# Attention of a hybrid encoder's first layer: one pair of PSUM banks for the scores in place of two, two banks for the tile sums, three for the transposes

## The chip, the cores and the metric

The kernel runs on the 8 cores of one Trainium2 chip as one program. Each core takes its own branch by a number that the host gives it; six cores do work, and no core waits for another. The metric is the device time in microseconds (us) of the slowest core, as the median of several runs. Engines are called by their names or by the profile's letters: PE is TensorE (PEld its weight loads), DVE is VectorE, ACT is ScalarE, POOL is GpSimd, SP is SyncE, which issues nearly all DMAs.

## The reference

Two layers of a streaming encoder work on 1024 prompt tokens and on 64 sample tokens with a past of 2048. In each layer a normed projection gives attention queries, keys, values and gate, an indexer's queries and keys, and the inputs of a retention branch. What matters here is the attention: for each query the indexer chooses 256 keys, and eight heads of 64 columns (two key groups) attend to these.

```
score = where(admissible, sum_h relu(q_idx . k_idx) * w_idx, -inf)
_, idx = top_k(score, k_sel)
logits = where(sel_ok, q . k[idx] * ATTN_SCALE, NEG_INF)
out = softmax(logits) . v[idx]
mixed = concat(out * silu(gate), retention * silu(gate_r))
h = h + mixed @ w_out;  h = h + sigmoid(rms_norm(h) @ ple_gate) * (p @ ple_proj)
```

The kernel does not gather. It turns the chosen set into a bias of 0 or a large negative number for every key, adds that to dense logits, and multiplies all keys. All large products are made of three products of 16-bit halves (high with high, high with low, low with high).

## The kernel before

**Who does what.** `ROLES` gives core 0 the tiles 0 to 7 (128 prompt tokens each) in layer 0 and tile 7 alone in layer 1; cores 1, 4, 5 and 6 have fewer tiles in layer 0, core 2 has the sample. A tile t sees (t + 1) x 128 keys.

**Stages of a layer.** Keys and values of all tiles; indexer, search of the threshold and the other projections; retention; and the attention stage with the output projection, which the change touches. Each is a block of its own: all engines meet at its end. `deferred` is true in layer 0 on every core but the sample's: the embedding gate is then computed only in layer 1, and the hidden state and the embedding product of each tile go to DRAM (`h_spill`, `p_spill`).

**The attention stage.** One Python list, `order`, is written out once, and every engine's program walks through it and picks its own part; so each engine's order is fixed, and the engines meet only at semaphores. Tiles come in the order 0, 7, 6, 5, 4, 3, 2, 1 (`ORDER`), each with eight heads; `g` counts heads over all tiles (0 to 63), so tile 7 is heads 8 to 15, tile 6 heads 16 to 23, tile 3 heads 40 to 47, tile 1 heads 56 to 63. For one head:

- `QK`: PE multiplies query and keys into a pair of banks of 1024 columns (`products`, line 3131). DVE adds the bias, scales, writes the logits to SBUF and takes the maximum in one instruction (`maxima`, line 3018); its second row, DVE_READ_ACCUMULATOR2, ends the read, and with it the pair of banks is free. ACT takes the exponential in place (`exps`, line 2937).
- `P`: PE transposes the probabilities of up to four blocks of 128 keys into one bank (`transposed`, line 3142). ACT writes the high half (line 2974), DVE the low half (line 3095), which frees the bank. Tiles 4 to 7 have two such groups a head, the others one.
- `V`: PE multiplies the halves with the values (`values`, line 3158), adding into one bank per tile (use "o").

After a tile's last head DVE reads that bank, divides by the sums and multiplies by the gate (`mixed`, lines 3048 and 3053). The first `V` of the next tile waits for the first of these if it writes to the same bank.

`QK` of head g+3 stands right behind the last `P` of head g (`open_head`), and `P` runs two groups ahead of `V`: for each group m the list has `P` of m+2, possibly `QK`, `V` of m, and then a filler for the previous tiles. Fillers (`WIDE`, `NARROW`) are the transposes of the mixed tile (MT) and of the normed hidden state (T0, T1), all line 3187, the output projection in quarters (line 381), and the embedding products pp0 and pp1 (line 3193), whose results ACT copies (line 2959). DVE frees the banks of MT, T0 and T1 in line 400 and those of the output projection in line 3067. Between these, `select_at` puts seven steps of selection for the next tile (lines 1180 to 1194) on DVE ahead of that tile's first head, and weights for layer 1 are split (lines 353, 360, 367, 369) as they come. The tail does what is left for the last tile, and also two projections for the next stage (`gate_ahead`, banks 5 and 6).

**Banks.** A `Ring` hands out banks in turn, and each use waits until the one that had the same bank before has been read:

```
OB = Ring(bank[0:1], ring_sems[0:1])          # tile sums: bank 0
BB = Ring(bank[1:2], ring_sems[1:2])          # MT, projections, pp: bank 1
LB = Ring(bank[0:1], ring_sems[6:7])          # tail, in turn with BB: bank 0
_, rT, rS = rings()   # rT: banks 2, 3;  rS: pairs 4-5 and 6-7
```

`rT` serves `P`, and in layer 0 also T0 and T1, and the tail's MT. `rS` serves the scores. PE's wait before a use is `if b.n: pe.wait_ge(b.freed, b.n)`, where b.n counts the earlier uses of the same bank.

Of the kernel before, what the change touches and what calls it, by code (L numbers as in the profile page):

```python
# [112 lines left out]
def build(nc, I, O):  # L113
# [3 lines left out]
    with ExitStack() as shared:  # L117
# [25 lines left out]
        def roles(n):  # L143

            core, tiles, own = ROLES[n]
            with nc.If_eq(role.val, core):
                program(nc, I, O, core, tiles, own, PS, lasting, sets, (q_spill, g_spill, h_spill, p_spill))
            if n + 1 < len(ROLES):
                with nc.Else():
                    roles(n + 1)  # L150
                    nc.sync.sem_clear(range(lasting["s_const"].num, lasting["s_const"].num + 1))
            nc.end_ifs()
# [4 lines left out]
def program(nc, I, O, core, tiles, own_last, PS, lasting, sets, spills):  # L157
# [4 lines left out]
    bank = [PS[:, 512 * i:512 * i + 512] for i in range(8)]  # L162
# [34 lines left out]
    with ExitStack() as ctx:  # L197
# [36 lines left out]
        def rings():  # L234
            return (Ring(bank[0:2], ring_sems[0:2]), Ring(bank[2:4], ring_sems[2:4]),
                    Ring([PS[:, 2048:3072], PS[:, 3072:4096]], ring_sems[4:6]))
# [16 lines left out]
        def use_set(which):  # L253

            S = sets[which].__getitem__
            return S, [(S(f"filled{i}"), S(f"freed{i}")) for i in range(8)], [S(f"s_stage{i}") for i in range(5) if f"s_stage{i}" in sets[which]]
# [25 lines left out]
        def first_use(which, i):  # L282

            return Use(sets[which][f"filled{i}"], sets[which][f"freed{i}"], 0, bank[i])
# [91 lines left out]
        def projection(layer, b, t, c, r, ks=range(KT)):  # L376

            w, here, slot = KVI if c == 0 else 512, slice(column(t), column(t) + r), weight(layer, c)
            for k in ks:
                for x, y in ((0, 0), (0, 1), (1, 0)):  # L380
                    last = nc.tensor.matmul(b.ap[0:r, 0:w], H16[:, x, k, here], slot[:, y, k, 0:w],  # L381
                                            start=k == 0 and x + y == 0, stop=k == KT - 1 and x == 1)
            return last
# [34 lines left out]
        for layer in range(DEPTH):  # L418
# [7 lines left out]
            deferred = layer == 0 and not sampled  # L426
# [4 lines left out]
            n_own = len(own)  # L431
# [11 lines left out]
            if not gated:  # L443
                S, ring_sems, s_stage = use_set(0)
# [16 lines left out]
                rA, rT = Ring(bank[0:2], ring_sems[0:2]), Ring(bank[2:5], ring_sems[2:5])  # L461
                LAG = 2
                use = {}
# [300 lines left out]
            else:  # L764

                S, ring_sems, s_stage = use_set(0)
# [19 lines left out]
                rA, rT, rG = Ring(bank[1:2], ring_sems[1:2]), Ring(bank[2:5], ring_sems[2:5]), Ring(bank[5:8], ring_sems[5:8])  # L786
                use = {}
# [410 lines left out]
            if solo:  # L1198
                t, last_tile = own[0], n_all - 1
                B, sems_b, _ = use_set(1)  # L1200
# [80 lines left out]
                for name in names:  # L1281
                    for q in range(2 if name == "rk1" else 0, 4):
                        atom(("PJ", name, q))
                    i = int(name[2:] or 0)
# [85 lines left out]
                rA, rT = Ring(bank[0:2], sems_b[0:2]), Ring(bank[2:4], sems_b[2:4])  # L1370
# [3 lines left out]
                use, decays = {"iq": rA.next(), "aq": rA.next()}, {}  # L1374
# [548 lines left out]
            S, ring_sems, s_stage = use_set(1)  # L1923
# [15 lines left out]
            rA, rT = Ring(bank[0:1], ring_sems[0:1]), Ring(bank[1:2], ring_sems[1:2])  # L1939
            rS = Ring([PS[:, 1024 * j:1024 * j + 1024] for j in range(1, 4)], ring_sems[2:5])  # L1940
            use = {}
# [180 lines left out]
            S, ring_sems, s_stage = use_set(2)  # L2122
# [20 lines left out]
            rA, rT, _ = rings()  # L2143
            use = {}
# [184 lines left out]
            S, ring_sems, s_stage = use_set(1)  # L2329
# [13 lines left out]
            rA, rT, _ = rings()  # L2343
            rS = Ring(bank[4:8], ring_sems[4:8])
            use = {}
# [302 lines left out]
            S, ring_sems, s_stage = use_set(2)  # L2648
# [6 lines left out]
            marks5, prefix5 = Q5[10].bitcast(bf16), Q5[11].bitcast(f16)  # L2655
            PP = Q5[15]
            load_piece, high, low, low_pool, split_to, n_pieces = splitter(layer, loads[4], Q5[12:15] + [U[:, 12288 + 512 * j:12800 + 512 * j] for j in range(2)], shared_from=0, every=1 if deferred else 2)
            OB = Ring(bank[0:1], ring_sems[0:1])
            BB = Ring(bank[1:2], ring_sems[1:2])
            LB = Ring(bank[0:1], ring_sems[6:7])  # L2660
            _, rT, rS = rings()

            PAIRS = HEADS // 2
            turns5 = PAIRS if sampled else HEADS
# [102 lines left out]
            for m, (g, n) in enumerate(pairs):  # L2767
# [24 lines left out]
                i, h = work[g]  # L2792
# [24 lines left out]
            use = {}  # L2817
            in_tail = 0
            for turn in order:
# [5 lines left out]
                elif kind == "V" and turn[2] == 0 and work[turn[1]][1] == 0:  # L2825
                    use["o", work[turn[1]][0]] = OB.next()
                elif kind == "P" or kind in ("MT", "T0", "T1") and turn[1] == n_own - 1:
# [16 lines left out]
            with nc.Block() as block:  # L2844
# [267 lines left out]
                def _(pe):  # L3112
# [91 lines left out]
                    def gate_ahead(j):  # L3204

                        t = tiles[gate_order[0]]
                        for i in range(2):
                            filled, freed = rS.sems[i]
                            pe.wait_ge(freed, (rS.count - i + 1) // 2)
                        for name in ("T0", "T1"):  # L3210
                            w = use[name, ORDER.index(t)]
                            pe.wait_ge(w.freed, w.n + 1)
                        for split, count in split_to(KT * (2 + j)):
                            pe.wait_ge(S(split), count)
                        b = first_use(0, 5 + j)
                        projection(layer, b, t, 10 + j, P).then_inc(b.filled, 1)

                    for what in order:
                        if what[0] == "QK":
                            products(what[1])  # L3220
                        elif what[0][:-1] == "ahead":
                            gate_ahead(int(what[0][-1]))
                        elif what[0] == "P":
                            transposed(*what[1:])
                        elif what[0] == "V":
                            values(*what[1:])
                        elif what[0] not in ("EXP", "MIX", "SEL", "W", "NORM", "TAKE", "PIN"):
                            part(*what)
# [85 lines left out]
```

## Time and profile before

| | us |
|---|---|
| median of 3 runs | 1079.76 |
| lowest, highest | 1077.5, 1108.81 |
| the profiled execution | 1074.94 |
| its span on core 0, first to last instruction | 1073.1 |

The numbers further on come from the one profiled execution; a position such as 532.28 is in us from the start of core 0's span. A row of the timeline gives start, duration, engine, line, operation and operands, how many instructions were merged (x4), and in brackets how long the engine sat idle before it and what ended that. Gaps under 0.15 us are not shown as idle. In the rows of waits the engine that waited stands left and the one that ended it right.

### The profile page before, as it was taken

The numbers are of one execution on the slowest core, as the hardware profiler recorded it, in microseconds if no ns is written. First come the engines' busy times: TensorE is split into PE (matmuls) and PEld (weight loads), VectorE is DVE, ScalarE is ACT, GpSimd is POOL, SyncE is SP. The second block draws the span as 40 slices with busy tenths as digits, with TensorE's granted clock in tenths as the row PEclk, the third lists the DMA queues.
The fourth block names the chain that finished last, engine by engine and source line by source line (L and its number), as shares of the span: only waits on it lengthen the run. The fifth ranks groups of instructions, "written<-read, shape, count | busy, mean of one in ns | idle before, by whom it ended". The sixth has DMA issues, their size and how long they took to land. (4 is left out here: it accounts for less than half of the span.)

```text
span 1073.1 us, 16377 instructions; the slowest of 8 cores (35.6 to 1073.1 us)
## 1 busy us (share of the span) xinstructions
PE 932.5 (87%) x5844; PEld 517.6 (48%) x5844; DVE 732.1 (68%) x1478; ACT 548.2 (51%) x1039; POOL 420.4 (39%) x573
## 2 busy tenths in 40 slices
PE   4869987999999999958888878997999979997985
PEld 3534433444455555535655545543555534443552
DVE  3765877686988878757888786524565757658552
ACT  4735755974134333337656665413343446784651
POOL 1850002631444444325323332102433537888290
PEclk9999998999999999978999999999999999998999
DMA  6522102331000001024323332206443222432120
GB/s 215 161 66 89 60 14 91 131 138 60 10 20 11 21 11 60 1 68 158 98 78 108 119 122 60 90 40 195 153 162 102 71 81 79 129 107 99 45 95 23
DMA packets 52826, 92.28 MB, mean 86 GB/s; under 512 B 8448, under 2 KB 18176, under 8 KB 52736
## 3 DMA queue, kind: packets, MB, share of 16 engines
q1 hardware_dynamic: 52320, 91.06, 25.8%
q8 instruction: 48, 0.79, 0.3%
q14 instruction: 42, 0.34, 0.1%
q10 hardware_dynamic: 416, 0.09, 0.0%
HBM read 74.35 MB, written 16.78 MB: 85 GB/s over the span
## 5 line engine op out<-in xcount | busy, mean ns | idle before, releaser
L381 PE MATMUL PS<-W,H 128*128 128x512 f16 (+1 forms) x2304 | 510.2, 377 | 18.4 <-DVE U L2271 9.3
L381 PEld LDWEIGHTS PS<-W,H 128*128 128x128 f16 x2304 | 224.0, 99 | 260.7 <-DVE U L2271 11.2
L1766 PE MATMUL PS<-W,H 128*128 128x512 f16 x552 | 127.2, 386 | 4.5 <-DVE H L400 2.7
L367 POOL TENSOR_SCALAR U<-U,cols 128x512 f32<-128x512 f32 (+1 forms) x84 | 75.7, 902 | 128.4 <-ACT W L353 127.1
L353 ACT ACTIVATE W<-U,cols 128x512 f16<-128x512 f32 (+1 forms) x168 | 113.9, 707 | 15.7 <-DMA U<-w_chunks 11.0
L369 POOL TENSOR_TENSOR W<-U,W 128x512 f16<-128x512 f32 x88 | 109.8, 1248 | 7.3
L1156 DVE TENSOR_SCALAR_CACHE_REDUCE KIT<-SC,cand,rank 128x384 bf16<-128x384 f32 (+1 forms) x124 | 107.8, 870 | 3.1
L1766 PEld LDWEIGHTS PS<-W,H 128*128 128x128 f16 x552 | 54.2, 99 | 69.7 <-issue 7.0
L360 DVE SCALAR_TENSOR_TENSOR W<-U,cols,W 128x512 f16<-128x512 f32 (+1 forms) x88 | 77.0, 892 | 8.3 <-ACT W L353 7.6
L3095 DVE SCALAR_TENSOR_TENSOR U<-PS,U 128x512 f16<-128x512 f32 (+3 forms) x96 | 52.8, 553 | 40.9 <-ACT U L2974 40.5
L2974 ACT ACTIVATE U<-PS 128x512 f16<-128x512 f32 (+3 forms) x96 | 46.2, 488 | 57.1 <-PE PS L3142 56.8
L1083 ACT ACTIVATE KIT<-SC,st 128x896 bf16<-128x896 f32 (+3 forms) x62 | 67.5, 1089 | 5.8 <-POOL st L1094 3.5
L3142 PE MATMUL PS<-ident,KIT 128*128 128x128 f32 x288 | 49.4, 281 | 16.8 <-DVE U L3095 13.0
L400 DVE SCALAR_TENSOR_TENSOR H<-PS,H 128x512 f16<-128x512 f32 x68 | 45.0, 684 | 13.1 <-ACT H L394 13.0
L2466 POOL TENSOR_TENSOR U<-U,cosT 128x1024 f32<-128x1024 f32 x8 | 18.8, 2355 | 89.3 <-DVE U L2512 89.3
L3158 PE MATMUL PS<-V,U 128*128 128x64 f16 x864 | 41.5, 194 | 12.1 <-DVE U L3048 12.1
L2937 ACT ACTIVATE KIT<-KIT,st 128x128 f32<-128x128 f32 (+7 forms) x64 | 49.3, 770 | 3.1 <-DVE st L3026 2.9
L3142 PEld LDWEIGHTS PS<-ident,KIT 128*128 128x128 f32 x288 | 35.3, 142 | 31.4 <-issue 13.1
L3018 DVE CUSTOM_DVE_ANT_0 KIT<-PS,SC 128x128 f32<-128x128 f32 (+7 forms) x64 | 47.9, 749 | 2.6 <-PE PS L3131 2.5
L3158 PEld LDWEIGHTS PS<-V,U 128*128 128x128 f16 x864 | 37.9, 99 | 21.5 <-DVE U L3048 14.2
L2427 ACT ACTIVATE U<-PS 128x512 f32<-128x512 f32 x8 | 4.8, 598 | 84.0 <-PE PS L381 84.0
L2247 POOL TENSOR_SCALAR st<-st 128x8 f32<-128x8 f32 x8 | 1.6, 199 | 117.6 <-DVE st L2267 117.6
(288 smaller groups left out, 1495.3 us busy)
## 6 DMA issues: line engine op xcount, KB each, us to landing
U<-w_chunks SPq DMA_DIRECT2D x176, 256.0 KB, 3.2
U<-x_prompt SPq DMA_DIRECT2D x16, 512.0 KB, 4.6
p_spill<-U SPq DMA_DIRECT2D x8, 512.0 KB, 4.8
h_spill<-U SPq DMA_DIRECT2D x8, 512.0 KB, 2.7
U<-h_spill SPq DMA_DIRECT2D x8, 512.0 KB, 4.6
KIT<-p_spill SPq DMA_DIRECT2D x8, 512.0 KB, 5.6
U<-w_kvi SPq DMA_DIRECT2D x16, 164.0 KB, 4.2
q_spill<-U SPq DMA_DIRECT2D x8, 256.0 KB, 3.5
```

The costliest lines, as they stand in the source:

```text
L353: nc.scalar.activation(hi, stage, ACT.Copy, scale=gain).then_inc(S("whi"), 1)
L360: nc.vector.scalar_tensor_tensor(lo, stage, gain, hi, ALU.mult, ALU.subtract).then_inc(S("wlo"), 1)
L367: nc.gpsimd.tensor_scalar(stage, stage, gain, 0.0, ALU.mult, ALU.add).then_inc(S("wscaled"), 1)
L369: nc.gpsimd.tensor_tensor(lo, stage, hi, ALU.subtract).then_inc(S("wlo_pool"), 1)
L381: last = nc.tensor.matmul(b.ap[0:r, 0:w], H16[:, x, k, here], slot[:, y, k, 0:w], start=k == 0 and x + y == 0, stop=k == KT - 1 and x == 1)
L1083: nc.scalar.activation(SIGNS[:, 0:length(t)], source(k), ACT.Sign, bias=bound(k), accum_out=tally(k)).then_inc(S("tally"), 1)
L1156: nc.vector.tensor_scalar(MARKS[:, 0:length(t)], tile_scores(j), cand[:, j:j + 1].bitcast(f32), rank[:, j:j + 1], ALU.is_ge, ALU.add, accu ...
L1766: last = nc.tensor.matmul(b.ap, H16[:, x, k, here], slot[:, y, k, :], start=starts and k == ks[0] and x + y == 0, stop=stops and k == ks[- ...
L2937: nc.scalar.activation(lg, lg, ACT.Exp, bias=NM[:, g % 4:g % 4 + 1], accum_out=DEN[:, 8 * (i % 2) + h:8 * (i % 2) + h + 1]).then_inc(S("pr ...
L3095: nc.vector.scalar_tensor_tensor(lo, src, P_SCALE, hi, ALU.mult, ALU.subtract).then_inc(b.freed, 1)
L3142: last = nc.tensor.transpose(b.ap[0:k, j * P:j * P + P], logits(g)[:, kt * P:kt * P + k], ident[:])
L3158: last = nc.tensor.matmul(o.ap[:, out], PT[m % 3][0:k, 512 * x + j * P:512 * x + j * P + P], V16[0:k, kt, y, at], start=kt == 0 and x + y ...
```

## The change

In layer 0 on every core but the sample's, the tile sums alternate over banks 0 and 6, the transposes turn over banks 2, 3 and 7, and the scores have banks 4 and 5 alone. Layer 1 and the sample's core keep the old rings. `gate_ahead`, which writes to banks 5 and 6, now waits for the last use of the one pair and for the last tile sum.

```diff
--- before.py
+++ after.py
@@ -2655,10 +2655,15 @@
             marks5, prefix5 = Q5[10].bitcast(bf16), Q5[11].bitcast(f16)
             PP = Q5[15]
             load_piece, high, low, low_pool, split_to, n_pieces = splitter(layer, loads[4], Q5[12:15] + [U[:, 12288 + 512 * j:12800 + 512 * j] for j in range(2)], shared_from=0, every=1 if deferred else 2)
-            OB = Ring(bank[0:1], ring_sems[0:1])
             BB = Ring(bank[1:2], ring_sems[1:2])
             LB = Ring(bank[0:1], ring_sems[6:7])
-            _, rT, rS = rings()
+            if deferred:
+                OB = Ring([bank[0], bank[6]], [ring_sems[0], ring_sems[5]])
+                rT = Ring([bank[j] for j in (2, 3, 7)], [ring_sems[j] for j in (2, 3, 7)])
+                rS = Ring([PS[:, 2048:3072]], ring_sems[4:5])
+            else:
+                OB = Ring(bank[0:1], ring_sems[0:1])
+                _, rT, rS = rings()
 
             PAIRS = HEADS // 2
             turns5 = PAIRS if sampled else HEADS
@@ -3204,9 +3209,10 @@
                     def gate_ahead(j):
 
                         t = tiles[gate_order[0]]
-                        for i in range(2):
-                            filled, freed = rS.sems[i]
-                            pe.wait_ge(freed, (rS.count - i + 1) // 2)
+                        _, freed = rS.sems[0]
+                        pe.wait_ge(freed, rS.count)
+                        w = use["o", n_own - 1]
+                        pe.wait_ge(w.freed, w.n + 1)
                         for name in ("T0", "T1"):
                             w = use[name, ORDER.index(t)]
                             pe.wait_ge(w.freed, w.n + 1)
```

## Rows read from the trace of the kernel before

**Rows 1.** The cores: us from first to last instruction, mean granted TensorE clock
```profile
core 0: 1073.1 us, clock 0.971
core 1: 957.7 us, clock 0.971
```

**Rows 2.** Stretches of core 0: length, busy PE PEld DVE ACT POOL, clock, DMA, GB/s
```profile
490.40:496.20 5.80, 3.33 (x27) 1.94 (x24) 3.77 (x11) 5.73 (x11) 3.72 (x5) 1.00 0.31 103
497.80:526.00 28.20, 27.27 (x289) 18.58 (x287) 24.16 (x44) 19.02 (x35) 11.45 (x13) 1.00 0.35 116
535.10:554.90 19.80, 17.36 (x182) 11.79 (x181) 18.59 (x36) 11.96 (x24) 4.30 (x4) 1.00 0.28 94
554.90:562.00 7.10, 7.10 (x71) 4.79 (x70) 4.14 (x10) 3.67 (x8) 1.86 (x2) 1.00 0.11 38
629.00:647.00 18.00, 12.90 (x129) 8.70 (x130) 17.59 (x46) 12.90 (x30) 6.05 (x7) 1.00 0.38 130
685.70:694.50 8.80, 6.23 (x60) 4.19 (x59) 8.15 (x24) 6.28 (x19) 2.45 (x4) 1.00 0.32 119
```

**Rows 3.** TensorE's waits, 476 to 736 us: us in total, times, longest us
```profile
PE PS L3142 <- DVE U L3095: 13.0, 12, 1.8
PE PS L3158 <- DVE U L3048: 12.1, 7, 2.8
PE PS L3187 <- DVE H L400: 1.1, 1, 1.1
```

**Rows 4.** Timeline of the stage's start: start us, us, engine, line, idle before, releaser
```profile
476.54 0.58 PE L3131 MATMUL PS<-KP,U 128*128 128x128 f16 x4 [1.68 <-PEq L2380]
...
477.16 0.08 DVE L3018 DVE_READ_ACCUMULATOR2_ANT st<- 128x1 f32 x1
...
485.42 1.91 PE L3131 MATMUL PS<-KP,U 128*128 128x512 f16 x4
...
486.50 0.08 DVE L3018 DVE_READ_ACCUMULATOR2_ANT st<- 128x1 f32 x1
...
496.14 0.52 PE L3158 MATMUL PS<-V,U 128*128 128x64 f16 x12 [2.47 <-DVE U L3048]
498.00 0.60 ACT L2959 ACTIVATE U<-PS 128x512 f32<-128x512 f32 x1 [1.57 <-PE PS L3193]
```

**Rows 5.** TensorE's waits in 530:562, 565:597, 600:628 us, three rows each
```profile
PE PS L3142 <- DVE U L3095: 1.7, 2, 1.1
PE PS L3158 <- DVE U L3048: 1.5, 1, 1.5
PE PS L3142 <- DVE H L400: 0.8, 1, 0.8
...
PE PS L3158 <- DVE U L3048: 1.3, 1, 1.3
PE PS L3142 <- DVE U L3095: 1.0, 1, 1.0
PE PS L3142 <- DVE H L400: 0.5, 1, 0.5
...
PE PS L3158 <- DVE U L3048: 1.1, 1, 1.1
PE PS L3142 <- DVE U L3095: 0.9, 1, 0.9
PE PS L3142 <- DVE H L400: 0.2, 1, 0.2
```

**Rows 6.** Timeline: score products and VectorE's read ahead of them, heads 19 and 63
```profile
527.78 0.92 PE L3131 MATMUL PS<-KP,U 128*128 128x512 f16 x4
...
527.98 0.08 DVE L3018 DVE_READ_ACCUMULATOR2_ANT st<- 128x1 f32 x1
...
690.73 0.38 PE L3131 MATMUL PS<-KP,U 128*128 128x256 f16 x2
...
691.05 0.08 DVE L3018 DVE_READ_ACCUMULATOR2_ANT st<- 128x1 f32 x1
```

## The prediction

> **What bounds the kernel now.** I read the cores first [rows 1]: core 0 takes 1073.1 us and the next longest is 115 us shorter, so only core 0 counts. It is the one with eight tiles in the first layer, and the change acts in the attention stage of that layer, which on core 0 runs from the first score product at 476.54 us [rows 4] to 735.7 us, where the next stage's first projection starts. The profiled execution took 1074.94 us for a span of 1073.1.
>
> Then the stage cut into stretches [rows 2]. Three kinds of stretch are to be seen. In 554.90 to 562.00 TensorE (PE) is busy all 7.10 us and VectorE (DVE) 4.14: PE sets the pace. The same holds for 497.80 to 526.00 (PE 27.27 of 28.20, DVE 24.16). In 629.00 to 647.00 it is the reverse: DVE 17.59 of 18.00, PE 12.90. There DVE does the selection steps of the next tile between its other work. And in 535.10 to 554.90 DVE is at 18.59 of 19.80 while PE has 17.36: close to both. The granted clock is 1.00 in all of them, so none is a matter of the clock.
>
> Last, what PE waited for [rows 3]: 13.0 us before transposes of probabilities for VectorE's low part (line 3095), 12.1 us at seven tile changes before the first value product for VectorE's normalising read of the tile sum (line 3048), 1.1 us once in the tail for line 400. With some 1.5 us before transposes for line 400 (per tile in rows 5) this is 27.7 us of waits that name exactly the banks that the change doubles (tile sums) or raises from two to three (transposes). Score products waited for a bank 0.2 us in all.
>
> **The change part by part.** No instruction is added or taken away: the same products, reads and transfers run in the same order on each engine. Only what each PE instruction waits for changes, and the waits in `gate_ahead`.
>
> *Two banks for tile sums.* The first value product of tile i+1 need no longer wait for the read of tile i. This takes away 12.1 us over seven places [rows 3], if nothing else is late there.
>
> *Three banks for transposes.* A transpose then needs the low part of three transposes back in place of two back. This takes away the 13.0, the 1.5 and the tail's 1.1 us, if nothing else is late.
>
> *One pair of banks for scores.* Product g+1 now needs VectorE's read of product g. I compared the start of each of the 63 later score products with the end of the read before it. In 44 the read had ended, often 1 to 3 us before. In 19 it had not; the first is head 1 (started at 476.70, inside the first row of rows 4; its read row, from 477.16 to 477.24, stands there too), the last head 63 (690.73 against a read row from 691.05 to 691.13), in rows 6, and the 19 overlaps sum to 13.1 us. This is the price if every one of them lands on the path.
>
> Now place by place, since gain and price fall at the same spots.
>
> Start, tiles 0 and 7 (476.5 to 498). Heads 0 to 2 are multiplied in a row. Head 1 starts 0.55 later and head 2 follows head 1's read; some 0.8 us are left of that when tile 0 runs. Head 9 (485.42) must wait for the read that ends at 486.58, 1.16 us [rows 4], and head 10 the same again, of which the first exponential of tile 7 sees the first only. ScalarE (ACT) is thus 1.8 us late at 490.4, and it has no idle time to make that up: 5.73 busy of 5.80 [rows 2]. Its next idle time is the 1.57 us before its copy at 498.00 [rows 4], and that copy is what PE's second embedding product waits for in the same bank. So the 2.47 us wait at 496.14 goes, PE reaches the embedding product early, and stands there for ScalarE. Result: 0.6 us later than before (bounds: 2.5 earlier, if ScalarE's lateness costs nothing; 2.3 later, if both holds of the scores are paid in full).
>
> Within tile 7 (to 526): PE-bound without such waits, nothing changes.
>
> Change to tiles 6, 5 and 4. Here the pattern is always the same, as in [rows 6] for tile 6: first a transpose waits for VectorE (three such waits, a part of the 13.0 us in rows 3); this wait I leave in full, since the score product behind it (527.78) now needs the read that ends at 528.06, so PE stands there instead, and 0.3 us longer (0.1 at tile 5, 0 at tile 4). Then come the wait of the tile sum and those of the transposes with the two of the hidden state among them, per tile [rows 5]: 1.5 + 1.7 + 0.8 = 4.0; 1.3 + 1.0 + 0.5 = 2.8; 1.1 + 0.9 + 0.2 = 2.2. I take these 9.0 us as gained, less 0.4 (bounds: 9.0, and about a third of it if VectorE is the one that paces all three tiles). What speaks for it: the reads that the score products need had ended 1.2 us or more before the next product in all of these heads (mostly 2 to 3 us), and behind the dense stretch of VectorE comes one where it has idle time (4.14 of 7.10 in rows 2), so that it catches up. What limits it: with PE nearly 4 us earlier, VectorE only 1.3 us earlier at 554.9, this slack is just used up in tile 6. If VectorE held PE to its own gain, tile 6 would give 1.3 in place of 3.7.
>
> Change to tile 3 (629 to 647): PE is idle 5.1 us there [rows 2], more than at any other change. I count none of it. VectorE has 0.4 us idle in 18, its work is the same, and each product of the scores is held to it (five of the 19 overlaps, 4.6 us, are here, none of them added either: they fall into time that PE would have waited). Bounds: nothing, and 5.1 gained, and the row of VectorE is so close to full that I take 0.
>
> Changes to tiles 2 and 1: the same at a smaller scale, VectorE 8.15 of 8.80 in the last [rows 2]. PE is idle 2.6 us in it, and I take the same for the other, 5.2 in both; the overlaps there are 3.8. I take 0.5 gained for both together (bounds: 3.8 lost, 5.2 gained).
>
> Tail: the transposes at 711.66 take a free bank, and the long gate and output products behind them start 1.1 us earlier [rows 3]. They run gapless into the end of the stage, so it counts in full. The waits in `gate_ahead` add nothing: the last tile sum is read long before the transposes ahead of it can start.
>
> Sum: +0.6 - 3.7 - 2.7 - 2.2 + 0 - 0.5 - 1.1 = -9.6 us. Against the profiled execution that is 1074.94 - 9.6 = 1065.3. The median of the runs is 4.8 us above that execution, so for the median I say 1079.76 - 9.6 = **1070 us**, 0.9% faster.
>
> The row at 527.78 shows a score product that starts 0.28 us before the read of the one before it has ended; that overlap is what a second pair of banks buys. The Trainium skill has a rule that speaks against this change (Perfetto Trace Analysis, Matmuls): independent groups of matmuls should rotate through different PSUM banks, so that the evacuation of one overlaps the products of the next. By that rule taken alone the scores are the wrong place to save, and the sum would be the 13.1 us of overlaps on top: some 1093 us (it is the far end of rival 2).
>
> **The rivals.** (1) *Nothing moves.* VectorE is the true bound at all tile changes, PE's waits only change their name. For it: 94 to 98% of VectorE in two stretches of rows 2. Against it: PE is at 100% between them, and VectorE has idle time there. Time: only the tail's 1.1 us is gained and the start's 0.6 lost, 1079 us. (2) *The scores' single pair decides*, the other side. Place: the 19 products that started before the read ahead of them was done. Price: up to 13.1 us; it decides as soon as the read of head g ends later than the rest of head g's work on PE, that is wherever the earlier PE uses up its slack of 1.2 to 3 us. Then the 9.6 us turn into 13.1 - 9.6 = 3.5 us lost, 1083 us; with none of the gains, 1093 us. For it: in 19 of 63 places the condition is met already. Against it: in 13 of these PE waited for VectorE next to them anyway, so the price falls into a wait that was there. (3) *All waits named in rows 3 go*, and PE stays ahead: 27.7 us less, 1052 us. Against it: VectorE would have to do tile 3's 18 us in 12.
>
> **How the numbers follow.** Forecast 57%, nothing moves 22%, the single pair decides 16%, all waits go 5%. What can be told from no change is about 2%, that is 21.6 us. Faster by over 2% takes nearly all of rival 3: 4%. Slower by over 2% takes more than the whole 13.1 us, so something unseen: 2%. Within 2%: 94%. The range: 1060 (the forecast with 5 us of tile 3 and the better bound at the start, less the scatter of 2 us between the two lower runs) to 1082 (rival 1, and rival 2 in part). Outside it I leave most of rival 3 and the upper half of rival 2.
>
> **What would show it.** Right: the waits of the first value products on line 3048 are gone at seven places; waits of transposes on line 3095 fall from 13.0 to 3 us or less; new waits of score products (line 3131) on VectorE's read of 8 to 20 us, most of them at 476 to 491, 629 to 642 and 661 to 692; the stage from its first score product to the first projection of the next takes 249.6 us in place of 259.2. Wrong: new waits on line 3131 inside tiles 6, 5 and 4 away from the tile changes, or VectorE waiting for score products there (rival 2); a stage of 258 us with the same total of PE's waits (rival 1); VectorE's dense stretch of tile 3 shorter than 17 us (rival 3). The forecast as a whole is wrong if the time lies above 1078 or below 1060.

## The result, and the profile after

The changed kernel takes 1065.97 us (median of 6 runs, 1063.59 to 1068.4) beside 1079.53 us before: a ratio of 0.9853, 95% interval 0.9811 to 0.9895. Two more comparisons on other occasions gave 0.9905 (0.9876 to 0.9934) and 0.9868 (0.9843 to 0.9893). That is 1.0 to 1.5% faster, inside the predicted range of 1060 to 1082 and under the 2% that count as clear; the forecast for the median was 1070. Some executions of either kernel run some per cent longer at a lower granted clock: the ratios leave them out, the medians and ranges include them, and one of the profiles used below (the changed kernel's whose stage starts at 502.03 us) is of such an execution.

The profiled execution takes 1066.86 us, its span 1065.1. First the waits of TensorE (PE) in the changed kernel, over the same part as in [rows 3]; the lines behind the scores' have moved by 5 (3131 is now 3136, 3018 is 3023, 2959 is 2964, 3048 is 3053, 3095 is 3100, 3142 is 3147, 3158 is 3163, 3193 is 3198).

```profile
PE PS L3136 <- DVE st L3023: 14.9, 19, 2.5
PE PS L3163 <- DVE U L3100: 2.0, 3, 1.0
PE PS L3198 <- ACT U L2964: 1.3, 3, 0.7
```

The 12.1 us on the read of the tile sum are gone without a rest, and no transpose waits for VectorE (DVE) any more: of the 13.0 us, 2.0 are left, and it is value products that wait there. In their place score products (line 3136) wait 14.9 us for the read of the head before, where they waited 0.2. So nearly 28 us of waits went and 17 came (14.7 and 2.0). Of the 14.9 us, 4.1 lie at the start, 1.7 at the changes to tiles 6, 5 and 4, 4.9 at tile 3 and 4.3 at tiles 2 and 1, so most of them where the prediction had put them.

Then the ends of the stage, in the changed kernel:

```profile
478.74 0.37 PE L3136 MATMUL PS<-KP,U 128*128 128x128 f16 x2 [1.68 <-PEq L2380]
...
727.42 5.34 PE L381 MATMUL PS<-W,H 128*128 128x512 f16 x24 [1.84 <-PEq L2849]
```

and its last row in the kernel before (the first is in [rows 4]):

```profile
735.72 5.34 PE L381 MATMUL PS<-W,H 128*128 128x512 f16 x24 [1.84 <-PEq L2844]
```

From the first score product to the first projection of the next stage it is 248.7 us in place of 259.2: 10.5 us shorter, and the same in two further profiles of the changed kernel (248.67 and 248.69). What lies behind the stage took 337.7 us in place of 337.3, and the first score product came 2.2 us later than before; in the profiles of all variants below, whose code ahead of the stage is the same, it comes anywhere from 476.05 to 480.5 (and at 502.03 in the execution named above, whose stage is the 248.67). In these profiles the change acts in its stage alone.

I took the starts of the same instructions from the timelines of both kernels; where the gain arises can be read from the differences. The gain counts from each kernel's first score product. The last row but one is the last group of value products.

| first product of | before | after | gained so far | in this part | predicted |
|---|---|---|---|---|---|
| head 12 (start) | 498.23 | 502.89 | -2.45 | -2.45 | -0.6 |
| head 18 (tile 7) | 524.40 | 529.13 | -2.5 | -0.1 | 0 |
| head 26 (change to tile 6) | 561.67 | 562.14 | 1.7 | 4.3 | 3.7 |
| head 34 (to tile 5) | 595.77 | 592.84 | 5.1 | 3.4 | 2.7 |
| head 42 (to tile 4) | 627.41 | 621.44 | 8.2 | 3.0 | 2.2 |
| head 51 (to tile 3) | 655.78 | 649.27 | 8.7 | 0.5 | 0 |
| last value product (to tiles 2, 1) | 705.09 | 698.10 | 9.2 | 0.5 | 0.5 |
| next stage (tail) | 735.72 | 727.42 | 10.5 | 1.3 | 1.1 |

### The profile page after: what moved, and what is told of

Its sections match the earlier page's. It is cut to its first block and busy times, and to the rows that moved or that the text cites. A ratio compares the mean times of both kernels' runs of the same rounds, so it can differ in the third digit from the quotient of the medians.

```text
span 1065.1 us, 16375 instructions; the slowest of 8 cores (34.1 to 1065.1 us)
## 1 busy us (share of the span) xinstructions
PE 935.5 (88%) x5844; PEld 519.7 (49%) x5844; DVE 732.4 (69%) x1478; ACT 547.9 (51%) x1039; POOL 418.5 (39%) x573
## 5 line engine op out<-in xcount | busy, mean ns | idle before, releaser
L3136 PE MATMUL PS<-KP,U 128*128 128x512 f16 (+3 forms) x192 | 45.9, 352 | 16.7 <-DVE st L3023 14.9
L394 ACT ACTIVATE H<-PS 128x512 f16<-128x512 f32 x68 | 38.3, 593 | 18.7 <-PE PS L1774 6.6
```

## The experiments

All of them start from the kernel after, and each keeps to its order of instructions; one leaves nine of them out. The steps below are read in the same way as in the table above.

**The three parts, one by one.** All three have the single pair for the scores; the first has nothing else of the change, the others one part of it. The edits:

```diff
 scores alone
-                OB = Ring([bank[0], bank[6]], [ring_sems[0], ring_sems[5]])
-                rT = Ring([bank[j] for j in (2, 3, 7)], [ring_sems[j] for j in (2, 3, 7)])
+                OB = Ring(bank[0:1], ring_sems[0:1])
+                rT = Ring(bank[2:4], ring_sems[2:4])
 with two banks for the tile sums: the rT line alone; with three for the transposes: the OB line alone
```

> Only the scores' part of the change: one pair of banks, with one bank for the tile sums and two for the transposes as before. My theory, with the changed kernel's profile in hand: it loses the 2.5 us of the start, and 0.2 to 0.8 us at the changes to tiles 6, 5 and 4, and most of its waits at tiles 3, 2 and 1 fall into waits that were there (1 us together): 3 to 6 us slower than the kernel before, stage (first score product to first projection of the next stage) 262 to 265 us. Rival 2 of the prediction (every overlap is paid): 13 us slower. If it costs nothing (0 to 1 us), the gain of the whole change has to come from the other two parts unreduced.

> Single pair of score banks and two banks for the tile sums, two for the transposes. Theory: the seven waits on the read of the tile sum go (12.1 us), those at tiles 3, 2 and 1 without profit, so about 5 us less than with the scores' part alone; net against before 0 to 2 us faster. Rival (the two other parts only work together, each alone is taken up by the other's wait): no better than the scores' part alone.

> Single pair of score banks and three banks for the transposes, one for the tile sums. Theory: the transposes' waits at tiles 6, 5 and 4 go (4.9 us in rows 5) and the tail's 1.1, so about 6 us less than with the scores' part alone; net against before 0 to 3 us faster. Rival (waits only change their name): within 1 us of the scores' part alone.

> The changed kernel again, beside the three parts on the same chip. The stage gave 10.5 us in the one profile, the timed runs gave more (13 us between medians). If the stage is all, a second profile gives a stage of 248 to 250 us and the timed difference lies at 9 to 12 us; if the change does something outside the stage, the difference stays at 13 us or more and shows in a profile as a shorter part before or after the stage.

| us gained against before | start | tile 7 | to 6 | to 5 | to 4 | to 3 | to 2, 1 | tail | stage |
|---|---|---|---|---|---|---|---|---|---|
| scores alone | -3.6 | -0.1 | 0.0 | 0.0 | 0.0 | 0.1 | -0.5 | 0.0 | -4.0 |
| with sums | -2.5 | -0.1 | 1.2 | 1.2 | 1.2 | 0.5 | -0.3 | 0.0 | 1.4 |
| with transposes | -3.6 | -0.1 | 3.0 | 2.2 | 1.8 | 0.1 | 0.2 | 1.3 | 5.1 |
| all (the change) | -2.5 | -0.1 | 4.3 | 3.4 | 3.0 | 0.5 | 0.5 | 1.3 | 10.5 |

The timed ratios on one chip, in that order: 1.0015 (0.9982 to 1.0049), 0.9981 (0.9964 to 0.9998), 0.9946 (0.9922 to 0.997), 0.9905 (0.9876 to 0.9934). Two things follow. At the changes to tiles 6, 5 and 4 the scores' single pair alone costs nothing, and the other two parts add up (1.2 + 3.0 beside 4.3): neither takes the other's gain, and VectorE's pace does not cut it. And nearly the whole price of the single pair alone is at the start.

With the tile sums' second bank the stage is 5.4 us shorter than with the scores alone, near the expected 5. With the transposes' third bank it is 9.1 us shorter, where I had expected 6, and its 5.1 us against before lie above the expected 0 to 3: at tiles 6, 5 and 4 it gave 7.0 us and not 4.9 (the waits of [rows 5] add up to 5.1; where the rest comes from is worked out in the next section), and at tiles 2 and 1 another 0.8.

The waits of the variant with the scores alone (the columns are us in total, times, longest):

```profile
PE PS L3147 <- DVE U L3100: 11.0, 11, 1.8
PE PS L3136 <- DVE st L3023: 7.8, 15, 1.0
PE PS L3163 <- DVE U L3053: 6.4, 7, 1.6
```

The score products' new 7.8 us stand beside 12.1 that have become 6.4 and 13.0 that have become 11.0: outside the start a new wait took the place of an old one, as I had put it for 13 of the 19 overlaps. At the change to tile 6, for example, head 19's product comes 0.34 us later, and the wait for the tile sum behind it is 1.14 us in place of 1.50. The timed ratio of this variant (1.6 us slower at the centre, at most 5.3) is lower than my 3 to 6; its stage of 263.2 us lies in the expected 262 to 265.

The repetition of the change gave a ratio of 0.9905, 10 us, which is the stage's 10.5 and within the expected 9 to 12; the one further below gave 0.9868, 14 us.

**The start.** I had the second hold, at head 10, without effect. The rows of the changed kernel there:

```profile
489.91 1.89 PE L3136 MATMUL PS<-KP,U 128*128 128x512 f16 x4 [1.01 <-DVE st L3023]
...
493.24 1.89 PE L3136 MATMUL PS<-KP,U 128*128 128x512 f16 x4 [1.01 <-DVE st L3023]
...
495.10 1.10 PE L3147 MATMUL PS<-ident,KIT 128*128 128x128 f32 x4
```

and of the kernel before:

```profile
487.56 1.52 PE L3131 MATMUL PS<-KP,U 128*128 128x512 f16 x4
...
489.77 0.66 PE L3142 MATMUL PS<-ident,KIT 128*128 128x128 f32 x4 [0.61 <-ACT KIT L2937]
```

Before, tile 7's first transposes waited for ScalarE's exponential. Now they stand on PE's queue behind head 10's product, which stands behind the read of head 9. They start 16.36 us into the stage and no longer 13.23. ScalarE's rows show the rest, first before, then changed: the exponential of head 8, and the copy of its first transposes.

```profile
488.49 1.14 ACT L2937 ACTIVATE KIT<-KIT,st 128x1024 f32<-128x1024 f32 x1
...
490.47 0.60 ACT L2974 ACTIVATE U<-PS 128x512 f16<-128x512 f32 x1 [0.75 <-PE PS L3142]
```

```profile
492.96 1.14 ACT L2942 ACTIVATE KIT<-KIT,st 128x1024 f32<-128x1024 f32 x1
...
496.23 0.60 ACT L2979 ACTIVATE U<-PS 128x512 f16<-128x512 f32 x1 [2.04 <-PE PS L3147]
```

Counted from the first score product, the exponential starts 2.27 us later than before (14.22 after 11.95) and the copy 3.56 us later (17.49 after 13.93). Between the two lie the transposes: they start another 0.86 us late behind head 10's product, and four of them take 1.10 us in place of 0.66. The 3.56 us equal the loss of the variant with the scores alone; in the changed kernel the wait for the tile sum that went gives 1.1 of them back.

The test puts head 9's product in banks 6 and 7, free at that time, and lets bank 7 join the transposes only from group 11 on:

```diff
+                            if n_own == 8 and g == 9:
+                                b.ap, scores_read[g] = PS[:, 3072:4096], 0
+                            elif n_own == 8 and g == 10:
+                                scores_read[g] = 9
...
-                rT = Ring(...)
+                    rT = LateRing(..., 11)     # two banks for 11 uses, then three
...
-                            if b.n:
-                                pe.wait_ge(b.freed, b.n)
+                            free = scores_read.get(g, b.n)
+                            if free > 0:
+                                pe.wait_ge(b.freed, free)
```

> The changed kernel with the start alone mended: head 9's product in banks 6 and 7, the transposes' third bank from group 11 on; tiles 0, 3, 2 and 1 as in the changed kernel. Theory (the 1.4 us that the prediction missed at the start came from the second hold, at head 10, which keeps the transposes of tile 7's first head behind it on TensorE, and from the slower clock granted meanwhile): without both holds the first score product of head 12 comes 2.4 to 3 us earlier than in the changed kernel, and the stage is as much shorter, 246 us. Rival (ScalarE alone set that delay, as the prediction had it): under 1 us. Everything from head 12 on should be as in the changed kernel to 0.1 us.

Head 12 starts 3.0 us earlier than in the changed kernel (21.11 us into the stage, after 24.15), the stage takes 245.9 us, and from head 12 to head 42 all steps are the changed kernel's to 0.01 us. The step to tile 3 is 0.25 us longer, beyond the 0.1 us that I had allowed: from some 619.8 to 623.1 us, behind 2.46 us in which PE stood idle before head 43's product, this execution was granted a clock of 0.50 (1.2 GHz). The changed kernel, with the same wait, kept 1.00 there. Timed: 0.9862 (0.984 to 0.9884), against 0.9868 for the changed kernel on the same chip, an advantage too small for these runs (four of them) to show. In this stretch the granted clock differs too; the windows cover the first 22 us of the stage in the kernel before, the changed one and this one (length, busy us of PE, PEld, DVE, ACT, POOL, then the clock):

```profile
476.54:498.54 22.00, 17.04 (x106) 9.99 (x107) 14.34 (x51) 14.26 (x42) 9.56 (x11) 0.73 0.54 172
```

```profile
478.74:500.74 22.00, 17.32 (x94) 9.62 (x94) 12.34 (x46) 12.36 (x38) 6.92 (x9) 0.56 0.48 150
```

```profile
476.05:498.05 22.00, 16.90 (x110) 9.76 (x111) 14.56 (x52) 14.94 (x43) 9.01 (x11) 0.76 0.55 168
```

The stage begins at the level of 1.2 GHz (0.50) and goes on at 2.4 (1.00); worked out from these means, the lower level lasts some 11.9, 19.4 and 10.6 us. It lasts longest in the changed kernel, where TensorE does fewer instructions in the stretch (94 beside 106 and 110). Head 10's four products take 1.89 us there, 1.52 before, and 1.03 with the hold gone:

```profile
487.63 1.03 PE L3159 MATMUL PS<-KP,U 128*128 128x512 f16 x4
...
489.81 0.66 PE L3170 MATMUL PS<-ident,KIT 128*128 128x128 f32 x4 [1.06 <-ACT KIT L2964]
```

With that, the transposes wait for ScalarE again, as before the change. How the 3.0 us divide between the order on PE and the slower clock the run does not separate; the 0.44 us by which the four transposes were longer are the part that is surely the clock's.

**Tiles of up to 512 keys.** In tiles 0, 3, 2 and 1 a head's scores fill one bank or less, so the pair can serve two heads. The variant:

```diff
+                            if narrow and g % 2:
+                                b.ap = PS[:, 2560:3072]
+                            scores_read[g] = g - 1 if narrow and after_narrow else g
```

> The changed kernel, but tiles of up to 512 keys (0, 3, 2 and 1) use the two banks of the pair in turn, one per head: their score products wait for the read two heads back, as in the kernel before. Theory (at tiles 3, 2 and 1 VectorE is the bound, the score waits of 9 us there are only where PE stands): of those 9.2 us at most 1 comes back, and 1 us in tile 0; stage 246.5 to 248 us in place of 248.7. Rival (these waits cost what they show): stage 239 to 241 us.

The stage takes 243.7 us: 5.0 less than the changed kernel's, and neither theory's figure. Tile 0 gives 1.4, tile 3 1.2, tiles 2 and 1 2.3 us. The waits of the variant:

```profile
PE PS L3143 <- DVE st L3029: 4.0, 7, 1.0
PE PS L3205 <- ACT U L2970: 3.4, 5, 1.3
PE PS L3170 <- DVE U L3106: 2.8, 4, 0.9
```

Of the 14.9 us of score waits 4.0 are left; of the two others 2.9 us more are there than in the changed kernel (3.4 for 1.3, 2.8 for 2.0). So 8 us of waits went for 5.0 us of time. At tiles 3, 2 and 1 all 9.2 us of score waits are gone, and 3.5 us of time came back. So my theory, that these waits are only where PE stands, holds for somewhat more than half of them. It was right that the change as a whole gains little there against before (1.0 us); it was wrong that VectorE leaves nothing to be had. Timed: 0.9833 (0.9813 to 0.9852).

**Less work for VectorE at tile 3.** The seven selection steps of tile 2 are left out (tile 2 is then attended with its raw scores as bias):

```diff
-                    if ORDER[i] in searched[:-1]:
+                    if ORDER[i] in searched[:-1] and not (deferred and ORDER[i] == 2):
```

> The changed kernel without the seven selection steps for tile 2 (nine VectorE instructions, 4.1 us, all beside tile 3's last heads), so tile 2 is attended with its raw scores as bias. Theory (VectorE is the bound at tile 3): the score waits at heads 43, 44, 46 and 48 (4.9 us) shrink and the stage is 2.5 to 4 us shorter than the changed kernel's. Rival (the order on PE and ScalarE paces that place): under 1 us.

The stage is 2.2 us shorter than the changed kernel's (246.45), all of it in the step to tile 3 (2.8 gained there, after 0.5). In the changed kernel the stretch shows these waits of score products, heads 43, 44, 46 and 48:

```profile
625.05 0.60 PE L3136 MATMUL PS<-KP,U 128*128 128x512 f16 x2 [2.46 <-DVE st L3023]
...
626.97 0.61 PE L3136 MATMUL PS<-KP,U 128*128 128x512 f16 x2 [0.50 <-DVE st L3023]
...
633.28 0.60 PE L3136 MATMUL PS<-KP,U 128*128 128x512 f16 x2 [1.18 <-DVE st L3023]
...
637.81 0.48 PE L3136 MATMUL PS<-KP,U 128*128 128x384 f16 x2 [0.74 <-DVE st L3023]
```

and without the selection:

```profile
624.64 1.07 DVE L3100 SCALAR_TENSOR_TENSOR U<-PS,U 128x512 f16<-128x512 f32 x2 [1.70 <-ACT U L2979]
...
626.37 0.60 PE L3136 MATMUL PS<-KP,U 128*128 128x512 f16 x2 [2.24 <-DVE st L3023]
...
627.96 0.60 PE L3136 MATMUL PS<-KP,U 128*128 128x512 f16 x2 [0.16 <-DVE st L3023]
...
637.12 0.49 PE L3136 MATMUL PS<-KP,U 128*128 128x384 f16 x2 [0.29 <-DVE st L3023]
```

The wait of 1.18 us (head 46) is gone and two are smaller, but head 43's hardly moves. The first of these rows shows why: VectorE's low halves, which stand in its queue ahead of the read that head 43 needs, wait 1.70 us for ScalarE's high half, without the selection as with it (in the changed kernel at 623.10). Head 43 is thus held by VectorE's order, in idle time, and not by its amount of work. 4.1 us less work gave 2.2 us, so VectorE's work paces about half of that place. This is a little under what the theory expected (2.5 to 4) and well over the rival.

**Both together.** The start mended and the narrow tiles on single banks:

> As y_narrow, and head 9 (the second of tile 7) has its product in banks 6 and 7, which no tile sum or transpose uses until then; the third bank of the transposes comes in from group 11 on. Theory: the two waits at heads 9 and 10 (1.0 us each shown) go, and the start is back to what it was before: 1.5 to 3 us off the stage against y_narrow. Rival (ScalarE, which has no idle time there, keeps the delay): under 0.7 us.

> The version with the start mended and tiles 0, 3, 2 and 1 on two single score banks, a second time, beside the changed kernel itself on this chip: stage 241 us, 7 to 8 us faster than the changed kernel and 17 to 21 us faster than the kernel before.

> The changed kernel once more, for the comparison on one chip: stage 248.7 us, 9 to 13 us faster than before. If a difference of 13 us or more holds here again, something outside the stage has changed; at 10 to 11 the stage is all.

The first run has a stage of 240.9 us, 2.8 less than with the narrow tiles alone, as the mended start gave without them: the two remedies are independent. Timed 0.9826 (0.9803 to 0.9849). The second has 242.7 us, 1.7 more than expected, and one row tells why:

```profile
656.92 0.39 PE L3162 MATMUL PS<-KP,U 128*128 128x256 f16 x2 [1.84 <-DMA U<-q_spill]
```

Tile 1's first score product waits for its queries to be read back. That load is issued when tile 3 has been mixed, and PE, which gets there 16 us ahead of the kernel before (counted from the start of the stage), finds it not yet in. In the first run's profile the same product has no wait (tile 2's first waits 0.4 us there). On this chip the medians are 1059.19 us for this version, 1066.54 for the changed kernel, 1080.67 for the kernel before: 0.9796 (0.9771 to 0.9821), against 0.9868 (0.9843 to 0.9893) for the change. It is 2.0% faster than the kernel before, at the edge of what counts as clear, and 0.7% faster than the changed kernel; that second figure is one between medians, without an interval.

## Why the prediction was right, and where not

- **What bounds it.** Core 0 and its first attention stage, with TensorE and VectorE in turn: the difference between the profiled stages arose there, place by place.
- **Tile sums and transposes.** The waits went as named. The gains at the changes to tiles 6, 5 and 4 were predicted as 8.6 us and measured as 10.7, in the right proportion but each too small. The step that failed is taking a wait's displayed idle time as its price. The changed kernel at the change to tile 5:

```profile
567.89 0.60 PE L3147 MATMUL PS<-ident,KIT 128*128 128x128 f32 x4
568.33 0.51 PE L3163 MATMUL PS<-V,U 128*128 128x64 f16 x12
```

and the kernel before:

```profile
567.22 0.60 PE L3142 MATMUL PS<-ident,KIT 128*128 128x128 f32 x4
569.14 0.52 PE L3158 MATMUL PS<-V,U 128*128 128x64 f16 x12 [1.32 <-DVE U L3048]
```

  From start to start it was 1.92 us and is 0.44: 1.48 gained where the row shows 1.32 idle. In the rows, matmuls overlap when nothing holds them (0.60 us long, the next starts after 0.44), and a wait ends that overlap too. Compared in the same way, each of the ten waits of [rows 5] cost 0.16 us more than it showed, 1.6 us together. Two more waits, of 0.09 and 0.11 us for ScalarE's exponential at tiles 5 and 4, lie below the 0.15 us that the view shows; without them the transposes came 0.25 and 0.27 us sooner. That makes the missing 2.1 us, to within 0.1.
- **The hold at tiles 6, 5 and 4** (0.3, 0.1 and 0). In the changed kernel it measures 0.32, 0.16 and 0.01 us, from start to start over the first transposes, value products and score product of each change. The transposes' wait itself went, and value and score products wait in its place. With the scores alone the hold costs 0.0, where I had expected 0.2 to 0.8: it falls into the wait for the tile sum.
- **Tiles 3, 2 and 1.** Predicted 0 and 0.5, measured 0.5 and 0.5. The reason given was only half right, so the number owes something to luck. At tile 3 VectorE's work paces about half of what is lost; the rows read started at 629.0, just behind an idle time of VectorE of 1.70 us (the low half at 629.07, which waited for ScalarE). And the single pair holds back 3.5 us at these tiles (1.2 and 2.3), which come back when it serves two heads.
- **The start.** Predicted 0.6 us lost, measured 2.45. ScalarE's lateness, taken as 1.8 us, was 3.56, while the 1.2 us that it would get back were nearly right (1.1). The step that failed is "head 10 the same again, of which the first exponential of tile 7 sees the first only". The exponential did not see the second hold (it was 2.3 us late, after the 1.8 forecast), but the transposes behind head 10's product on PE did, and they ran at the lower clock, on which the prediction had no term. The bound of 2.3 that I gave for both holds in full was where it came out, and a little beyond.
- **The tail.** 1.1 predicted, 1.3 measured.
- **The sum** of 9.6 stands beside 10.5: two errors of about 2 us with opposite signs, the start's and the overlap's, so that the sum comes this close is luck. Between the medians it was 13.6 us, and the 1070 came out as 1066.
- **The rivals.** "Nothing moves" fails on the stage's 10.5 us. "The single pair decides" has its place at the start, at 3.6 us of the 4.0 with the scores alone, under a third of the 13.1. With the other two parts in place it holds back more: the version with both remedies has a stage 7.8 us shorter than the changed kernel's. "All waits go" fails as 17 us of others came. The rule of the Trainium skill (Perfetto Trace Analysis, Matmuls) that independent groups should rotate through banks was right as to the direction: giving up the scores' second pair alone cost 4.0 us, if not 13.1, and the variant that gives the narrow tiles their rotation back is 5.0 us shorter than the changed kernel.

**Open.** The timed difference (by the ratios 16, 10 and 14 us in three comparisons) is on average above the stage's 10.5; no profile shows a second place, since what lies before and behind the stage varies by some us between executions of unchanged code. For the second repetition I had put down that 13 us or more would mean a change outside the stage; it came to 14 (12 to 17), and its profile shows a stage of 248.69 us with 478.2 ahead of it and 337.5 behind. The excess does not go with the gain: worked out from the ratios, the timed difference is above the stage's by -0.2 to 5.5 us over all the comparisons here, and the variant with the scores alone, which is slower, has 2.4 of it. The one profiled execution of the kernel before, of 1074.94 us, is 4.8 us under the median of 1079.76, so it may not show what a usual one loses. The cause stays open.

## What to carry to other kernels

Share out PSUM banks by what each wait costs on the path and not by its size. Here a third bank for the transposes gave 9.1 us and a second for the tile sums 5.4, while the scores' second pair was worth 4.0 by itself; at tile 3, where VectorE is busy nearly all the time, the whole change gave 0.5. A wait on an in-order engine also delays what stands behind it, so look at the second and third instruction in the queue before calling a wait hidden. And price a removed wait from start to start of its neighbours, not by the idle time between them.

## What the runs showed of the hardware

- The stage is reproducible: between three profiles of the changed kernel, on more than one chip, the steps from tile to tile agree within 0.02 us.
- A stretch at the lower clock grew with the holds: mean granted clock 0.73, 0.56 and 0.76 over the first 22 us of the stage in the kernel before, the changed one and the one with the start mended. Head 10's four products took 1.52, 1.89 and 1.03 us in them: 1.89 us all at 1.2 GHz, 1.03 at 2.4.
